# Memory keys, memory values and halo in ten pieces within the past tiles, with later transfers and later weight splits

## The chip, the cores and the metric

The kernel runs on 8 cores of one Trainium2 chip, each core with one eighth of the sequence. The time is the device time in microseconds (us) of the slowest core. Every time below comes from such runs or from one profiled execution of the kernel before.

## What is computed

The reference is one hybrid encoder layer over 4096 frames of 1024 numbers, cut here to what the change touches:

```python
proj = rms_norm(x, g_norm) @ w_in            # split into gq gk gv gz lr | sq sk sv sz | xq xz
log_a = log_sigmoid(lr @ w_a2 + b_a) / 16    # decay of the linear attention, chunks of 64
o_g = gla_chunk_causal(gq, gk, gv, log_a)    # state = g_end * state + k_dec^T v, chunk after chunk
o_s = swa_with_sinks(rope(sq), rope(sk), sv) # window of two chunks: needs the tile before, the halo
kv  = rms_norm(mem, g_mem) @ w_mem_kv        # 256 memory tokens: keys and values, 256 columns each
o_x = softmax(xq @ k^T) @ v                  # cross-attention into the memory
x   = x + concat(o_g*silu(gz), o_s*silu(sz), o_x*silu(xz)) @ w_out
```

## The kernel before, in words

A core owns four tiles of 128 frames. Its linear-attention state depends on all frames before them, so it first walks over up to 28 tiles of the past, the nearest first. After 15 of them (NEAR) a flag says whether any decay is left; in this data none is, and the rest is skipped. The work stands in three stretches.

**The opening.** Past tile 0 is projected (`past_project`, `w_pk` being the key and low-rank columns of the weights times the norm gain `gn`). Beside it PE multiplies the memory (`memT`, turned, times the gain) by the key half of `w_mem` (`memory_keys`, out 128x256, two calls), the halo tile by the key and value weights (`halo_project`, 128x272), and the memory by the value half (`memory_values`, 128x256, two calls). These are float32 products: each `mm` of them shows as two MATMULs in the trace. PE then waits for the results to be read (`MEM_VALUES`, `HALO_KV`) and only then enters the loop. VectorE (DVE) also works out the rope angles here, in some 25 small steps, and ScalarE (ACT) loads the table of sines and then that of exp and ln again.

**The loop over past tiles 1 to 14** (`for i in range(1, NEAR)`), one body on each engine:

- PE: four `past_sum(i - 1, part)` (k_dec turned times x, 12 MATMULs of 128x512), between them `past_lrT(i)` (turns the low-rank part) and `past_z(i)`; then the first half of `past_project(i + 1)`, `past_cum(i)` (running sum of the log decays), in some tiles `group_top`, and `past_project_rest(i + 1)`.
- DVE: `past_low_rank`, `past_lrT`, `past_low`, some blocks of a weight split (`split_high`, `split_low`), `past_la`, `past_mean(i + 1)`, `past_kdec`, `past_nearer`, and in every third tile the scale of the next weight group (`group_bound`, `group_scale`).
- ACT: `past_key`, `past_log` (abs, exp, ln), `past_square(i + 1)`, `past_decay`, `past_high(i + 1)`, and between them `split_beside`: the magnitudes and high halves of the weight groups KVL, SQ, GQK, XQZ, GV (three tiles for each).

PE's next `past_sum` waits for `past_kdec`, that for `past_decay`, that for `past_cum`, that for `past_la`, that for `past_log`, that for `past_z`, that for the copy of `past_lrT`. This ring and PE's own work, in whichever order the waits fall, set a tile's time.

**After the loop** PE projects the core's own tile 0 group by group (KVL, SQ, then after the flag the last four `past_sum`, GQK, XQZ, GV, GZ, SZ). Groups GZ and SZ are split here. ACT first takes the magnitudes of SZ, then copies the summed rows `g_rows` out of PSUM; DVE first takes `group_bound(SZ)`, then copies its half. PE's `state_rows` waits for all four copies (G_OUT). The room of the raw SZ weights is that of KVL and XQZ before it, so SyncE's queue issues `raw_load(SZ)` only once XQZ is split (`split_through(sp, XQZ)`). The projection KVL of tile 1 waits for the PSUM bank that `gz_out` of tile 0 frees, a DVE instruction.

**SyncE's queue** issues the transfers in the order written. Each past tile has a turned copy (`past_load_turned`, waits for the projection two tiles back) and a plain one (`past_load`, waits for `past_square` and `past_low` two tiles back), 512 KB each; the weight groups are 1 MB (KVL) or 2 MB, the memory's four parts 1 MB each. A wait in this queue holds back all that is behind it.

Lines of the profile: L1888 is `mm`, L1983 `past_lrT` on PE, L1921 `to_all`, L1260 `memory_turned`, L1295 `past_low`, L1304 `past_low_rank`, L1318 `past_la`, L1347 the last step of `past_kdec`, L1218 `split_low`, L756 `memory_rows`, L786 `magnitudes`, L892 the sines, L448 `raw_load`, L1529 the copy of `g_rows` on DVE, L1363 the gates.

Of the kernel before, what the change touches and what calls it, by code (L numbers as in the profile page):

```python
# [124 lines left out]
def build_kernel(nc, x, mem, pos, g_rows_in, w_groups, w_a2_b, g_gla, sinks, w_mem, w_out, g_final, x_past, x_past_t,  # L125
                 mem_t, w_past, core_masks, out):
    ctx = ExitStack()
    with ctx:
# [49 lines left out]
        small = sb("small", [P, 288])  # L178
# [3 lines left out]
        def column(n):  # L182
            used[0] += n
            assert used[0] <= 288
            return small[:, used[0] - n:used[0]]
# [26 lines left out]
        far_flag = column(1).bitcast(I32)  # L212
        p_lr = sb("p_lr", [P, GLA_LR])
# [54 lines left out]
        mem_in = W[:, GOFF[GZ]:GOFF[GZ] + 2 * D].rearrange("p (b d) -> p b d", b=MB)  # L268
# [74 lines left out]

        def past_ps(i):
            return (proj[0], turn[1])[i % 2][:, 0:PAST_COLS]
# [4 lines left out]
        halo_ps = kv_ps[:, 0:GCOLS[KVL]]  # L350
# [15 lines left out]
        def read_out(name, n, lag=0):  # L366
# [8 lines left out]
            mem_in_s memT_in gn_in past_top_s wa2_pos_in  # L375
# [28 lines left out]
        HALO_XT, HALO_PS, HALO_KV, HALO_ROPE_T, HALO_ROPE, HALO_K2, HALO_V, HALO_KT_PS, HALO_KT = (int(n) for n in np.cumsum([1, 1, 1, 4, 2, 1, 1, 1, 1]))  # L404

        MEM_TOP, MEM_MEAN, MEM_RS, MEM_KEYS = (int(n) for n in np.cumsum([KD, MB, MB, 2]))
        MEM_SQUARE, MEM_RS_ALL, MEM_VALUES = (int(n) for n in np.cumsum([MB, 1, MB]))
        MEM_KEYS_PS, MEM_RS_PS, MEM_VALUES_PS = (int(n) for n in np.cumsum([2, 1, MB]))
# [3 lines left out]

        proj_ps = [sem(f"proj_ps{g}") for g in range(NG)]
# [32 lines left out]
        def _(sp):  # L446
# [31 lines left out]
            sp.dma_start(wa2[0:GLA_LR + 1, :], w_a2_b).then_inc(s["wa2_pos_in"], 16)  # L478
            sp.dma_start(pos_in, pos).then_inc(s["wa2_pos_in"], 16)
            past_load_turned(1)  # L480
            sp.dma_start(memT, mem_t).then_inc(s["memT_in"], 16)
            sp.dma_start(mem_w[:, :, 0:XA_W], w_mem[:, :, 0:XA_W]).then_inc(memw_in[0], 16)
            past_load(1)
            sp.dma_start(mem_in, mem.rearrange("(b p) d -> p b d", p=P)).then_inc(s["mem_in_s"], 16)
            raw_load(KVL)
            sp.dma_start(mem_w[:, :, XA_W:2 * XA_W], w_mem[:, :, XA_W:2 * XA_W]).then_inc(memw_in[1], 16)
            for dst, source in ((gg, g_gla), (sink_b[:], sinks.partition_broadcast(P)), (masks, core_masks)):
                sp.dma_start(dst, source).then_inc(memw_in[1], 16)  # L488

            sp.wait_ge(s["halo"], HALO_XT)  # L490
            past_load_turned(2)
            raw_load(SQ)
            past_load(2)

            sp.wait_ge(s["halo"], HALO_PS)
            sp.dma_start(x_in[:, 0, :], x[0:P, :]).then_inc(x_in_s[0], 16)
            raw_load(GQK)

            for i in range(3, NEAR):
                past_load_turned(i)  # L500
                past_load(i)
                if i == 7:
                    split_through(sp, KVL)
                    raw_load(XQZ)
                if i == 10:
# [52 lines left out]
        def _(pool):  # L558
            g = nc.gpsimd
            g.memset(ident[:], 0.0).then_inc(s["misc_set"], 1)  # L560
# [10 lines left out]
            pool.wait_ge(s["misc_set"], 11)  # L571
# [39 lines left out]
            def past_pow(i):  # L611
# [3 lines left out]
                if i == 2:  # L615
                    pool.wait_ge(s["halo"], HALO_KV)
# [33 lines left out]
            for i in range(NEAR):  # L650
                if i + 1 < NEAR:
# [1743 lines left out]
```

## Time and profile before

| | us |
|---|---|
| median of 3 runs | 419.73 |
| lowest, highest | 419.37, 424.28 |
| the profiled execution | 419.22 |
| its span, slowest core (1) | 417.5 |
| spans of the 8 cores | 415.0 to 417.5 |
| mean granted TensorE clock of the cores | 0.996 to 0.999 |

The profiled execution is 1.7 us longer than its span and 0.5 us below the median of the runs. PE is busy 386.3 us of the span (93%), DVE 269.7 (65%), ACT 218.2 (52%), POOL 50.4 (12%). A timeline row gives start, length, engine, line, operation, what is written from what, a count and in brackets the idle time before it with what ended it. Matmuls overlap, so their pace is the distance of starts, not the mean length.

### The profile page before, as it was taken

How to read it: one execution, taken by the hardware profiler on the slowest of the kernel's cores; microseconds unless marked ns; L12 is line 12 of the kernel's file. 1: busy time of each engine (PE TensorE's matmuls, PEld its weight loads, DVE VectorE, ACT ScalarE, POOL GpSimd, SP SyncE). 2: the span in 40 equal slices, each digit the busy share in tenths (PEclk: the TensorE clock that was granted, in tenths of full speed). 3: DMA queues.
4: the chain of work that ended last, by engine and by line, in shares of the span. 5: the costliest groups of instructions: out<-in, count | busy, mean ns of one | idle time of the engine just before them, and what ended most of it. 6: DMA issues, size and time to landing. Idle time of an engine off the chain costs nothing.

```text
span 417.5 us, 6715 instructions; the slowest of 8 cores (415.0 to 417.5 us)
## 1 busy us (share of the span) xinstructions
PE 386.3 (93%) x2345; PEld 226.0 (54%) x2345; DVE 269.7 (65%) x679; ACT 218.2 (52%) x390; POOL 50.4 (12%) x118
## 2 busy tenths in 40 slices
PE   0997889999999899999999999999999999998993
PEld 0676555565556555476555556455654555455531
DVE  0692367878878789678627825674557478984542
ACT  1167386987778878664166743632243473632110
POOL 4111021121102110010020101110110100012000
PEclk9999999999999999999999999999999999999999
DMA  7999953484768432303022330000058021001102
GB/s 180 303 287 285 328 193 112 142 285 169 225 228 283 171 111 95 104 2 116 36 102 102 102 102 0 2 2 0 2 203 297 6 101 52 2 0 52 50 5 97
DMA packets 12201, 51.52 MB, mean 123 GB/s; under 512 B 1777, under 2 KB 3842, under 8 KB 10114
## 3 DMA queue, kind: packets, MB, share of 16 engines
q1 hardware_dynamic: 12162, 51.03, 37.1%
q8 instruction: 21, 0.34, 0.3%
q14 instruction: 18, 0.15, 0.1%
HBM read 48.92 MB, written 2.10 MB: 122 GB/s over the span
## 4 chain that ended last, share of the span: by engine, by line
PE 73%; DVE 8%; SPq 7%; issue 6%; ACT 2%; DMA 2%; DVEq 0%; POOLq 0%; POOL 0%; ACTq 0%
PE proj L1888 49%; PE score L1888 9%; PE turn L1888 4%; PE decay_ps L1888 3%; SPq L488 3%; DMA small<-core_masks 2%; PE kv_ps L1888 2%; SPq L457 2%; DVE W L1218 1%; PE turn L2274 1%; PE score L2118 1%; PE turn L1897 1%; ACT decay L850 1%; PE turn L2296 1%; DVE decay L1343 1%
## 5 line engine op out<-in xcount | busy, mean ns | idle before, releaser
L1888 PE MATMUL proj<-W,hT_hi 128*128 128x512 f16 (+1 forms) x448 | 125.7, 365 | 0.0
L1888 PE MATMUL proj<-W,hT_lo 128*128 128x512 f16 (+1 forms) x224 | 81.7, 365 | 0.0
L1888 PEld LDWEIGHTS proj<-W,hT_hi 128*128 128x128 f16 x448 | 42.3, 98 | 44.6 <-issue 3.1
L1888 PE MATMUL proj<-w_pk,hT_hi 128*128 128x272 f32 x128 | 34.9, 421 | 10.3 <-DVE w_pk L1389 10.3
L1888 PEld LDWEIGHTS proj<-w_pk,hT_hi 128*128 128x128 f32 x128 | 26.1, 206 | 16.5 <-issue 10.2
L1888 PEld LDWEIGHTS proj<-W,hT_lo 128*128 128x128 f16 x224 | 21.9, 98 | 23.2
L1888 PE MATMUL turn<-w_pk,hT_lo 128*128 128x272 f32 x112 | 28.1, 393 | 0.0
L619 POOL TENSOR_TENSOR small<-small 128x1 f32<-128x1 f32 x15 | 12.7, 847 | 120.4 <-DVE small L1287 120.4
L1888 PE MATMUL proj<-W 128*128 128x512 f16 x120 | 26.6, 379 | 0.0
L1218 DVE SCALAR_TENSOR_TENSOR W<-scratch,small,W 128x512 f16<-128x512 f32 (+1 forms) x40 | 25.8, 684 | 0.0
L1363 DVE SCALAR_TENSOR_TENSOR gates<-tanh_z,proj 128x512 f32<-128x512 f32 (+1 forms) x12 | 7.2, 598 | 25.8 <-ACT tanh_z L877 25.7
L877 ACT ACTIVATE tanh_z<-proj,small 128x512 f32<-128x512 f32 (+1 forms) x12 | 7.4, 616 | 31.1 <-PE proj L1888 30.9
L1888 PEld LDWEIGHTS turn<-w_pk,hT_lo 128*128 128x128 f32 x112 | 21.0, 190 | 4.8 <-issue 0.3
L1888 PE MATMUL score<-W,gqk 128*128 128x512 f16 x84 | 22.3, 380 | 1.0 <-issue 0.8
L808 ACT ACTIVATE tanh_z<-gates 128x1024 f16<-128x1024 f32 x15 | 15.6, 1042 | 11.7 <-DMA gates<-x_past 11.7
L786 ACT ACTIVATE W<-scratch,small 128x1365 f32<-128x1365 f32 (+3 forms) x15 | 19.8, 1318 | 0.5
L799 ACT ACTIVATE W<-scratch,small 128x512 f16<-128x512 f32 (+1 forms) x25 | 15.5, 670 | 6.9 <-DVE small L1196 6.9
L1888 PEld LDWEIGHTS proj<-W 128*128 128x128 f16 x120 | 11.5, 98 | 13.8 <-issue 0.6
L999 ACT ACTIVATE x_hi<-W 128x512 f16<-128x512 f32 x8 | 5.0, 626 | 25.6 <-DVE W L1634 19.9
L1888 PE MATMUL proj<-W,w_pk 128*128 128x512 f32 x40 | 17.9, 597 | 0.0
L1295 DVE SCALAR_TENSOR_TENSOR W<-gates,small,W 128x1024 f16<-128x1024 f32 x14 | 17.7, 1264 | 0.0
L820 ACT ACTIVATE W<-gates,small 128x1024 f16<-128x1024 f32 x14 | 16.0, 1144 | 0.7 <-POOL small L619 0.4
(336 smaller groups left out, 726.0 us busy)
## 6 DMA issues: line engine op xcount, KB each, us to landing
scratch<-w_group SPq DMA_DIRECT2D x4, 2048.0 KB, 11.6
gates<-x_past SPq DMA_DIRECT2D x15, 512.0 KB, 5.6
w_pk<-w_out SPq DMA_DIRECT2D x5, 1024.0 KB, 5.2
hT_hi<-x_past_t SPq DMA_DIRECT2D x8, 512.0 KB, 4.2
W<-w_group SPq DMA_DIRECT2D x2, 2048.0 KB, 14.9
W<-w_out SPq DMA_DIRECT2D x2, 2048.0 KB, 8.7
hT_lo<-x_past_t SPq DMA_DIRECT2D x7, 512.0 KB, 7.5
W<-w_mem SPq DMA_DIRECT2D x2, 1024.0 KB, 16.7
```

Of the source, the lines that this page charges most:

```text
L457: sp.dma_start(x_p[b], x_past[i]).then_inc(x_past_in[b], 16)
L488: sp.dma_start(dst, source).then_inc(memw_in[1], 16)
L619: g.tensor_tensor(p_rs[:, i % 2:i % 2 + 1], p_ms[:, i % 2:i % 2 + 1], minus_half[:, 0:1], ALU.pow)\
L786: a.activation(junk, raw_rooms[RAW[g][0]][:, begin:end], ACT.Abs, scale=g_top, accum_out=w_parts[:, g, part:part + 1]).then_inc(s["w_sum_s ...
L799: a.activation(w_hi(g)[:, k, :], raw(g)[:, k, :], ACT.Copy, scale=block_scale(g, k))\
L808: a.activation(square_junk, x_p[i % 2], ACT.Square, accum_out=p_ss[:, i % 2:i % 2 + 1])\
L820: a.activation(x_split[split_buf(i)][:, 0, :], x_p[i % 2], ACT.Copy, scale=p_rs[:, i % 2:i % 2 + 1])\
L877: a.activation(tanh_z[:, 0:width], ps[:, cols], ACT.Tanh, scale=unscale_half[:, g:g + 1])\
L1218: v.scalar_tensor_tensor(out=w_lo(g)[:, k, :], in0=raw(g)[:, k, :], scalar=block_scale(g, k), in1=w_hi(g)[:, k, :], op0=ALU.mult, op1=ALU. ...
L1295: v.scalar_tensor_tensor(out=buf[:, 1, :], in0=x_p[i % 2], scalar=p_rs[:, i % 2:i % 2 + 1], in1=buf[:, 0, :], op0=ALU.mult, op1=ALU.subtra ...
L1363: v.scalar_tensor_tensor(out=gates[:, n.p, at:at + width], in0=tanh_z[:, 0:width], scalar=1.0, in1=ps[:, cols], op0=ALU.add, op1=ALU.mult) ...
L1888: return t_.matmul(o, lhsT=l, rhs=r, start=first, stop=last)
```

## The change

The memory and halo products leave the opening. They become ten pieces of 8 `mm` with 128x128 results: two for the halo (tiles 1 and 2), four for the memory keys (tiles 5 to 8), four for the values (tiles 9 to 12), each between the first half of the next projection and `past_cum(i)`, in the PSUM bank that tile i's projection has left. Their readers on ACT and DVE follow at the end of the tile; the memory's other steps move into tiles 2 to 4 and 13. The weight splits begin one tile later (`divmod(i - 1, 3)`), and what no longer fits stands behind the loop. `past_low_rank(i + 1)` moves ahead of `past_nearer(i)`. In the opening ACT scales `w_pk` and then loads its two tables, DVE does the angles first, with one multiply instead of eight. The order of the transfers changes as shown; the halo's turned tile is loaded once more, into `x_in`.

```diff
@@ sync
             sp.dma_start(gn_gm, g_rows_in).then_inc(s["gn_in"], 16)
-            past_load_turned(0)
+            sp.dma_start(pos_in, pos).then_inc(s["gn_in"], 16)
...
+            past_load_turned(0)
             past_load(0)
...
+            raw_load(KVL)
+            past_load_turned(2)
+            sp.dma_start(x_in[:, 0, :], x_past_t[0]).then_inc(x_in_s[0], 16)
+            past_load(2)
+            raw_load(SQ)
+            past_load_turned(3)
+            past_load(3)
             sp.dma_start(memT, mem_t).then_inc(s["memT_in"], 16)
+            past_load_turned(4)
+            past_load(4)
+            sp.dma_start(mem_in, mem.rearrange("(b p) d -> p b d", p=P)).then_inc(s["mem_in_s"], 16)
             sp.dma_start(mem_w[:, :, 0:XA_W], w_mem[:, :, 0:XA_W]).then_inc(memw_in[0], 16)
...
+                if i == 5:
+                    raw_load(GQK)
+                    sp.wait_ge(s["halo"], HALO_V_PS)
+                    sp.dma_start(x_in[:, 0, :], x[0:P, :]).then_inc(x_in_s[0], 16)
+                if i == 6:
+                    sp.dma_start(mem_w[:, :, XA_W:2 * XA_W], w_mem[:, :, XA_W:2 * XA_W]).then_inc(memw_in[1], 16)
...
-                if i == 12:
-                    raw_load(GZ)
+            sp.wait_ge(s["mem_pe"], MEM_VALUES_PS)
+            raw_load(GZ)
             split_through(sp, XQZ)
             raw_load(SZ)
@@ scalar
-            split_high(GV, 2, HIGH_A)
-            for part in range(1, PARTS):
+            split_high(GV, 0, HIGH_A)
+            for part in range(PARTS):
                 magnitudes(GZ, part)
@@ vector
-                g, phase = divmod(i, 3)
+                g, phase = divmod(i - 1, 3)
                 last_near = i == NEAR - 1
-                past_low_rank(i)
...
+                if not last_near:
+                    past_low_rank(i + 1)
                 past_nearer(i)
                 if phase == 0:
                     group_scale(g)
+                if i == KEYS_AT - 3:
+                    memory_turned(0, KD // 2)
+                if i == KEYS_AT - 2:
+                    memory_turned(KD // 2, KD)
+                if i == KEYS_AT - 1:
+                    memory_row_scales()
+                if KEYS_AT <= i < KEYS_AT + 4:
+                    memory_keys(i)
...
-            split_low(GV, (6, 7, 0, 1, 2, 3, 4))
+            split_low(XQZ, (4,))
+            split_high(GV)
+            split_low(GV, (5, 6, 7, 0, 1, 2, 3, 4))
@@ tensor
+            def beside(i):
+
+                halo, memory = HALO_AT <= i < HALO_AT + 2, KEYS_AT <= i < VALUES_AT + 4
+                if halo or memory:
+                    pe.wait_ge(past["k"], i + 1)
+                    pe.wait_ge(past["lr"], i + 1)
+                    (halo_piece if halo else memory_piece)(i)
...
-            memory_keys(0)
             past_cum(0)
-            memory_keys(1)
-            halo_project()
-            memory_row_scales()
-            memory_values()
-
-            pe.wait_ge(s["mem_act"], MEM_VALUES)
-            pe.wait_ge(s["halo"], HALO_KV)
...
                 if i + 1 < NEAR:
                     past_project(i + 1)
+                beside(i)
                 past_cum(i)
```

How the instructions stand on PE, first in the opening of the kernel before, from the second projection to the first sums of the loop (`score<-W` are memory products, `kv_ps<-scratch,x_in` the halo, `score<-x_in,gqk` the first sum):

```order
L1888 MATMUL turn<-w_pk,hT_lo 128x272 x4
L1888 MATMUL score<-W 128x256 x8
L1888 MATMUL proj<-la,after 128x256
L1888 MATMUL score<-W 128x256 x8
L1888 MATMUL kv_ps<-scratch,x_in 128x272 x8
L1947 MATMUL decay_ps<-ident,memT_k_hi 128x128 x2
L1888 MATMUL score<-W 128x256 x16
L1888 MATMUL score<-x_in,gqk 128x512 x3
```

The same place on PE in the changed kernel, and tile 1 with the first halo piece (`turn<-scratch,x_in`):

```order
L1916 MATMUL turn<-w_pk,hT_lo 128x272 x4
L1916 MATMUL proj<-la,after 128x256
L1916 MATMUL score<-x_in,gqk 128x512 x3
L2037 MATMUL turn<-ident,p_lr 16x128
L1916 MATMUL score<-x_in,gqk 128x512 x3
L1916 MATMUL proj<-wa,lrT 128x256
L1916 MATMUL decay_ps<-x_in,gqk 128x512 x3
L1916 MATMUL kv_ps<-x_in,gqk 128x512 x3
L1916 MATMUL proj<-w_pk,hT_hi 128x272 x4
L1916 MATMUL turn<-scratch,x_in 128x128 x8
L1916 MATMUL proj<-la,after 128x256
```

All memory and halo products have left the place ahead of the first sum, and 8 `mm` of 128x128 stand ahead of the running sum of tile 1. Behind the loop, ACT of the changed kernel between the last decay and the flag (`W<-scratch x5` is the high half of GV, `W,small<-W,small` the magnitudes of GZ, `W,small<-scratch,small` those of SZ):

```order
L873 ACTIVATE decay<-proj 128x256
L825 ACTIVATE W<-scratch,small 128x512 x5
L812 ACTIVATE W,small<-W,small 128x1365 x2
L812 ACTIVATE W,small<-W,small 128x1366
L884 ACTIVATE qkv<-proj,small 128x272
L812 ACTIVATE W,small<-scratch,small 128x1365 x2
L812 ACTIVATE W,small<-scratch,small 128x1366
```

Before, three blocks of GV and two parts of GZ stood there; two blocks and one part have moved behind the loop.

## Rows read from the trace of the kernel before

**Rows 1.** Busy time by stretch: opening, loop, the core's tile 0, slowest core.
```profile
core 1: us, PE busy (x) PEld busy (x) DVE busy (x) ACT busy (x) POOL busy (x), PEclk, DMA share, GB/s
0.00:45.89 45.89, 30.83 (x120) 23.91 (x121) 20.12 (x73) 17.58 (x31) 8.88 (x30) 1.00 0.93 268
45.89:160.11 114.22, 107.70 (x469) 64.92 (x470) 89.71 (x240) 88.88 (x160) 16.93 (x33) 1.00 0.60 203
160.11:206.80 46.69, 45.94 (x283) 26.56 (x283) 35.09 (x86) 25.57 (x40) 2.45 (x7) 1.00 0.17 58
```

**Rows 2.** Timeline of PE in the opening: start, length, idle time before in brackets.
```profile
10.26 6.92 PE L1888 MATMUL proj<-w_pk,hT_hi 128*128 128x272 f32 x16 [10.26 <-DVE w_pk L1389]
...
23.19 3.69 PE L1888 MATMUL score<-W 128*128 128x256 f32 x16 [0.16 <-DVE W L1260]
...
32.30 3.91 PE L1888 MATMUL kv_ps<-scratch,x_in 128*128 128x272 f32 x16 [1.53 <-DMA scratch<-w_group]
...
38.18 7.14 PE L1888 MATMUL score<-W 128*128 128x256 f32 x32 [1.75 <-DMA small<-core_masks]
45.89 0.82 PE L1888 MATMUL score<-x_in,gqk 128*128 128x512 f16 x3 [0.57 <-ACT mem_v L769]
```

**Rows 3.** Timeline of DVE in the opening.
```profile
20.87 2.19 DVE L1260 TENSOR_SCALAR W<-W,small 128x256 f32<-128x256 f32 x8
22.97 0.42 DVE L1318 SCALAR_TENSOR_TENSOR la<-proj,la_e 128x256 f32<-128x256 f32 x1
...
30.09 1.28 DVE L1295 SCALAR_TENSOR_TENSOR x_in<-gates,small,x_in 128x1024 f16<-128x1024 f32 x1
...
32.06 0.43 DVE L1347 TENSOR_TENSOR gqk<-decay,gqk 128x256 f16<-128x256 f32 x1
```

**Rows 4.** Timeline of ACT in the opening.
```profile
29.14 1.06 ACT L756 ACTIVATE x_hi<-W 128x1024 f16<-128x1024 f32 x1 [1.40 <-DMA W<-mem]
...
33.03 1.28 ACT L892 ACT_TABLE_LOAD   x1
```

**Rows 5.** Timeline of PE, past tile 2, from its first sum to the next tile's.
```profile
55.91 0.82 PE L1888 MATMUL score<-W,gqk 128*128 128x512 f16 x3 [0.28 <-DVE gqk L1347]
...
59.35 2.00 PE L1888 MATMUL turn<-w_pk,hT_lo 128*128 128x272 f32 x8
61.19 0.59 PE L1888 MATMUL proj<-la,after 128*128 128x256 f32 x2
...
63.51 0.82 PE L1888 MATMUL score<-W,gqk 128*128 128x512 f16 x3
```

**Rows 6.** Waits of PE: line, waited for, us in total, times, longest.
```profile
PE turn L1983 <- DVE p_lr L1304: 4.5, 7, 1.1
```

**Rows 7.** Narrow products on PE (timeline), weight loads of 256-wide ones (groups by form).
```profile
177.19 1.04 PE L2099 MATMUL score<-ident,gates 128*128 128x128 f32 x8
178.06 0.60 PE L2099 MATMUL decay_ps<-ident,gates 128*128 128x128 f32 x4
...
L1888 PEld LDWEIGHTS score<-W 128*128 128x128 f32 x64 | 12.0, 190 | 4.1 <-DVE memT_k L1279 2.0 <-DVE W L1260 0.6
```

**Rows 8.** One of the 5 us stretches of the opening, columns as in rows 1.
```profile
30.00:35.00 5.00, 3.46 (x16) 2.64 (x15) 3.31 (x11) 4.53 (x9) 2.81 (x4) 1.00 0.99 301
```

**Rows 9.** Behind the loop: timeline of SyncE, ACT and DVE; time to landing of that transfer.
```profile
151.20 0.33 SPq L448 DMA_DIRECT2D scratch<-w_group  x1
DMA to landing us min/median/max: 8.5/8.5/8.5
...
165.99 1.42 ACT L786 ACTIVATE W<-scratch,small 128x1365 f32<-128x1365 f32 x1
...
162.96 4.70 DVE L1218 SCALAR_TENSOR_TENSOR W<-scratch,small,W 128x512 f16<-128x512 f32 x7
...
172.79 0.69 DVE L1529 COPY gates<-decay_ps 128x512 f32<-128x512 f32 x1
...
203.91 0.68 DVE L1363 SCALAR_TENSOR_TENSOR gates<-tanh_z,proj 128x512 f32<-128x512 f32 x1
```

More of the change, by code:

```diff
@@ L484, in _ @@
[L484 to L492, printed above, removed]
@@ L559, in _ @@
             g = nc.gpsimd
+            for j in range(ROPE_HALF):
+                g.memset(inv_freq[:, j:j + 1], float(rope_inv[j])).then_inc(s["misc_set"], 1)
             g.memset(ident[:], 0.0).then_inc(s["misc_set"], 1)
@@ L650, in _ @@
             for i in range(NEAR):
+                if i == KEYS_AT - 1:
+                    for b in range(MB):
+                        memory_pow(b)
                 if i + 1 < NEAR:
@@ L653, in _ @@
                     past_key_scale(i + 1)
[L654 to L657 removed]
+                if i == HALO_AT + 2:
                     halo_rope()
@@ L878, in project_out @@
                         .then_inc(s["tanh_s"], 1)
-            exp_ln_table()
-            past_square(0)
-            past_key(0)
-            past_log(0)
-            past_high(0)
-            past_square(1)
-            past_decay(0)
-            memory_rows()
-            past_high(1)
+            act.wait_ge(s["gn_in"], 2 * 16)
+            for k in range(KD):
+                act.wait_ge(wpk_in[k * 2 // KD], 16)
+                a.activation(w_pk[:, k, :], w_pk[:, k, :], ACT.Copy, scale=gn[:, k:k + 1]).then_inc(s["wpk_s"], 1)
             act.wait_ge(s["ang_done"], 1)
@@ L894, in _ @@
             exp_ln_table()
-            memory_row_scales()
-            for part in range(PARTS):
-                magnitudes(KVL, part)
-            act.wait_ge(s["halo"], HALO_PS)
-            act.wait_ge(past["rs"], 1)
-            a.activation(qkv[:, 1, SWA_W:SWA_W + GCOLS[KVL]], halo_ps, ACT.Copy, scale=p_rs[:, 0:1])\
-                .then_inc(s["halo"], 1)
-            memory_values()
+            past_square(0)
+            past_high(0)
+            past_log(0)
+            past_square(1)
+            past_key(0)
+            past_decay(0)
+            past_high(1)
+            for part in range(PARTS - 1):
+                magnitudes(KVL, part)
             def split_beside(i, slot):
-                g, phase = divmod(i, 3)
+                g, phase = divmod(i - 1, 3)
                 if phase == 0:
@@ L1394, in _ @@
             past_mean(0)
+            dve.wait_ge(s["misc_set"], SET)
+            dve.wait_ge(past["rs"], 1)
+            v.tensor_copy(halo_rs, p_rs[:, 0:1]).then_inc(s["halo"], 1)
             past_low_rank(0)
@@ new lines, in halo_piece @@
+            def halo_piece(i):
+                part = i - HALO_AT
+                if i == HALO_AT:
+                    pe.wait_ge(s["halo"], HALO_XT)
+                    wait_raw(pe, KVL)
+                for k in range(KD):
+                    ins = mm(beside_ps(i), halo_xT[:, k * P:(k + 1) * P], halo_w[:, k, part * SWA_KVW:(part + 1) * SWA_KVW],
+                             k == 0, k == KD - 1)
+                ins.then_inc(s["halo"], 1)
+            def beside(i):
[4 more added lines that the diff above has]
+                    (halo_piece if halo else memory_piece)(i)
```

282 lines of the change are left out of this document (142 added, 140 removed).

## The prediction

> **What bounds the kernel now.** I read the busy time by stretch first [rows 1]. Up to 45.89 us, the opening, PE works only 30.8 us, while the DMA engines are busy 93% of the time at 268 GB/s. In the loop over past tiles 1 to 14, from 45.89 to 160.11, PE works 107.7 of 114.2 us; in the core's tile 0 behind it, up to 206.80, where tile 1's first projection starts, 45.9 of 46.7 us. So PE is the bound everywhere but in the opening, and only idle PE time can be won: moving products into the loop doesn't remove them.
>
> Then I read the timeline of PE in the opening [rows 2]. The first projection (10.26 + 6.92 = 17.18) waits for DVE's scaling of `w_pk`, which waits for its transfer. Behind it stand the memory keys (twice 3.7 us, one row shown), the halo 3.91, the values 7.14, and waits of 1.5 and 1.8 us for transfers. The loop's first sum starts at 45.89 and waits last for ACT's reading of the values. DVE has the first tile's `past_la` at 22.97 but reaches `past_low` only at 30.09, behind the rope angles [rows 3].
>
> Last I read one tile of the loop that has no extra work, tile 2 [rows 5]: first sum to first sum is 63.51 - 55.91 = 7.60 us. The running sum starts at 61.19, and from it to the next tile's sum are 2.32 us, both PE's own way (the second half of the projection) and the ring over decay and `past_kdec`; tile 2's first sum waited 0.28 us for that ring's last step. The loop would take 13 x 7.60 plus some 5.4 for the last tile, which has no projection: 104.2. It takes 114.2; some 10 us are stalls, of them 4.5 in 7 waits for `past_low_rank` [rows 6], the rest later in the same tiles, where DVE is late with the low-rank copy or with `past_la`.
>
> **The opening shortened.** Out go PE's 3.7 x 2 + 3.91 + 7.14 = 18.4 us of products and their waits. What stays is the chain of past tile 0. `w_pk` now leads the queue, ahead of a 512 KB tile, so it lands 1 to 1.5 us earlier; but ACT scales it (some 0.43 us a block by its 128x272 copies), and PE needs the turned tile too, so I let the first projection end where it did, at about 17. ACT now loads the two tables, 1.28 us each [rows 4], ahead of `past_square(0)`, which makes the row scale ready at about 16.5: just in time, with 0.5 us to spare. `past_la(0)` stays at about 22.9 and takes until 24.0 with its two copies. Then `past_low` and `past_kdec` follow at once instead of at 30.09: in rows 3 they take from 30.09 to 32.06 + 0.43 = 32.49, 2.4 us. Less 0.5, because ACT takes the logs before the key: first sum at 24.0 + 2.4 - 0.5 = 25.9, 20.0 us earlier. If the row scale is late, a microsecond of it goes.
>
> **The pieces in the loop.** A piece is 8 `mm`, 16 MATMULs, of 128 columns. No row of before shows float32 products with 128 weight columns and 128 moving columns. From below: the turns of 128x128, 8 in 178.06 - 177.19 = 0.87 us, 0.109 each [rows 7], so a piece is 1.74 us. From above, if the narrower result saved nothing: 7.14/32 = 0.223 each, 3.57 us. The weight load, 190 ns [rows 7], is longer than the first value; at 190 ns a piece would be 3.04. But these loads already stand beside each other and the matmuls, since a float32 matmul of half the columns should stream in half of 0.223, 0.112. I take 0.112, 1.8 us a piece, 18 us for ten: the narrow halves cost what the wide ones did, 18.4.
>
> The Trainium skill (TensorE: Matmul & The Clock Gate, Back-to-back issue gap) says that in a stream of weight loads and matmuls each 128-column matmul takes about 81 ns, against 56 for one without its load, a factor of 1.45. Applied to 0.112 as an estimate it would make a piece 2.6 us and the time 8 us longer. Rows 7 show the turns, which also load weights each time, at 0.109 without such an addition, but their loads are shorter than those of products; I keep it as a rival.
>
> Each of the ten tiles so grows from 7.60 to 9.4. The piece stands ahead of the running sum, so the ring's 2.3 us behind it don't change, and DVE and ACT, at 89.7 and 88.9 us of 114.2 [rows 1], have more room in a longer tile. That pays back stalls. What stays of them, by tile: `past_low_rank` ahead of `past_nearer` takes away the 4.5 us, but four group scales on DVE still hold back the low-rank copy, 0.35 us each (1.4). Half of `memory_turned` in each of tiles 2 and 3 is 2.19/2 = 1.1 us [rows 3], of which 0.5 shows in each next tile (1.0). `memory_rows` is ACT's two squares of 1.06 and their sums [rows 4], 2.4 us ahead of tile 4's key and logs, a tile without a piece: 0.6 on top. Its row scales: 0.5 in tile 5, and 0.25 for two turns. `x_square` in tile 12: 0.4. `memory_bounds` in tile 13, again without a piece, 1.0 to 1.3; its tops then hold up tile 14's low rank and copy by 1.1. Group tops on PE 0.8. Together 7 us in place of 10. The loop is then 104.2 + 18.0 + 7 = 129.2, and the core's tile 0 starts at 25.9 + 129.2 = 155.1, 5.0 us earlier.
>
> **Transfers.** The queue stands behind `past_low(0)` until about 24.6 and then has 12.6 MB to bring up to past tile 6: the tiles, SQ, GQK and three memory parts. At 0.30 MB/us [rows 8] that is 42 us, so tile 6 lands at 67; its square and projection are wanted at about 66. At the opening's 268 GB/s [rows 1] it is 47 us, 71.6. I book 1 us of waiting: the gain at tile 0 is 4.0.
>
> **Behind the loop.** Two things have moved there. First, the last block of XQZ is now split behind the flag, 3.5 us after tile 0's first projection (162.96 - 160.11 = 2.85, and 0.67 for the block) [rows 9]; before, the transfer of raw SZ was issued at 151.20 and took 8.5 us [rows 9], long ready. Now it lands 3.5 + 0.1 + 8.5 = 12.1 us after that start. ACT's three magnitudes, 1.63 us each (first 1.42 row at 165.99, with its reading of the sum), end at 17.0; DVE's copies of `g_rows` start then, against 172.79 - 160.11 = 12.7 before, but PE wants them only from 17.0 on, so `state_rows` is 1.6 us late. The chain copies, GZ scale, split, SZ scale, ACT's split and table, gates of GZ is rigid: 203.91 + 0.68 - 172.79 = 31.8 us [rows 9], less 0.3 it waited for PE. The bank for tile 1's first projection is free at 17.2 + 31.5 = 48.7 to 49 instead of the 46.7 at which PE started it. That loses 2.3 us of the 4.0. Second, the extra DVE work (one split block, three high, one low: 0.7 + 1.3 + 0.7 on the 4.70 of [rows 9]) and ACT's 2.9 us lie beside PE's SQ and GQK and cost nothing by themselves; if SZ landed at once, they would set the same chain at about 14.
>
> Sum: 419.2 - 20.0 + 18.0 - 3.0 + 1.0 + 2.3 = 417.5; I take 417.3, rounding towards rival 1 below. The sum is against the profiled execution, 0.5 below the median. From tile 1 on nothing changes.
>
> **Rivals.** (1) The stalls vanish: longer tiles hide all of them and transfers are in time. The loop is 104.2 + 18 + 1, the gain 20 - 8.9 = 11.1 at tile 0 and 8.8 at the end: 410.5. For it: DVE and ACT idle 25 us each in the loop [rows 1]. Against: tiles 3, 4, 13 and 14 have no piece and get new work. (2) The weight loads set the pieces' pace: 0.16 to 0.19 us a MATMUL, 2.6 to 3.0 us a piece, 8 to 12 us more: 425 to 429. The rule of the skill named above would give the lower end. (3) The slower side: the past tiles starve. From tile 5 on, each plain and turned tile stands in one queue behind a 2 MB group and a memory part; at 268 GB/s tile 6 is 5.6 us late, and tile 7 behind another part again by 1 or 2. This decides against the change once the waiting passes 2.7 us (the 1.0 booked and the 1.7 to 1.9 won); 6 to 7 us of it give 423. (4) The change wins in the opening, but nothing at the end, as tile 0's rigid chain starts late by more than 2.3 us (raw SZ takes 12 us to land): 419 to 421.
>
> **Chances.** Forecast 0.50, rival 1 0.13, rival 2 0.12, rival 3 0.15, rival 4 0.10. The forecast's own range is 414 to 419.5. The range reaches into rivals 3 and 4, to 422, and towards rival 1, to 412.5. A measurement of this kernel tells about 2% from no change: below 410.9 (rival 1, two thirds of it) 0.09, above 428.1 (the far ends of rivals 2 and 3) 0.05, within 0.86.
>
> **What would show it.** Right: the first sum of tile 1 at 25 to 27; 128x128 products at 0.11 us; tiles of 9.4 us with a piece, 8 to 9 without; tile 0's first projection at 154 to 157; a PE wait of 1 to 2 us ahead of `state_rows` and a shorter one ahead of tile 1's first projection. Wrong: waits of PE or ACT for `x_past` transfers in tiles 3 to 7, weight loads back to back at 190 ns, a row scale that comes after the first projection, or a tile 1 that starts above 28.

## The result and the profile after

The changed kernel takes 452.37 us, the median of 5 runs (449.98 to 488.8), against 421.64 of the kernel before: 1.076 times as long, 95% interval 1.0687 to 1.0834. The forecast was 417.3, within 412.5 to 422.0. The profiled execution took 452.16, its span is 449.5 on core 5. In each of the five runs four to eight cores had a mean granted clock (the TensorE clock that the chip granted, 1.00 being 2.4 GHz) near 0.92 or lower; the spared cores, always in pairs (0 and 1, 2 and 3, ...), had spans of 413 to 424 us, where the kernel before has 415 to 418. So one number holds two things: what the change does to the order of the work, and a lower clock for a third of the execution. The prediction had only the first; later sets on three chips took them apart. A run in which no core falls to a clock of 0.81 is called clean below; none of these five is, so the 1.076 isn't the price of the order of the work, and ratios below compare clean runs where a kernel had any.

The timeline of PE in the changed kernel, core 5 (compare [rows 2, 5]):

```profile
11.50 6.92 PE L1916 MATMUL proj<-w_pk,hT_hi 128*128 128x272 f32 x16 [11.50 <-ACT w_pk L907]
...
27.19 0.85 PE L1916 MATMUL score<-x_in,gqk 128*128 128x512 f16 x3 [1.79 <-DVE gqk L1374]
...
33.15 2.76 PE L1916 MATMUL proj<-w_pk,hT_hi 128*128 128x272 f32 x8
35.74 1.95 PE L1916 MATMUL turn<-scratch,x_in 128*128 128x128 f32 x16
37.53 0.60 PE L1916 MATMUL proj<-la,after 128*128 128x256 f32 x2
...
76.49 0.82 PE L1916 MATMUL score<-W,gqk 128*128 128x512 f16 x3
85.86 0.82 PE L1916 MATMUL score<-W,gqk 128*128 128x512 f16 x3
...
157.66 0.39 PE L1916 MATMUL proj<-W,hT_hi 128*128 128x272 f16 x2
...
171.19 2.72 PE L1916 MATMUL score<-W,gqk 128*128 128x512 f16 x6 [5.20 <-issue]
```

The first sum stands at 27.19, not at 45.89. A piece takes 37.53 - 35.74 = 1.79 us, a tile with one 85.86 - 76.49 = 9.37. But eight MATMULs of the projection take 2.76 us at 33.15 where they took 2.00 [rows 5], and behind the loop PE stands idle for 5.20 us ahead of the last tile's sums, waiting for nothing but "issue". These sums stand right behind the branch on the far flag.

What SyncE and ACT did there, and DVE behind them (core 5):

```profile
161.26 0.33 SPq L465 DMA_DIRECT2D scratch<-w_group  x1
...
172.52 1.43 ACT L812 ACTIVATE W<-scratch,small 128x1365 f32<-128x1365 f32 x1 [6.31 <-DMA scratch<-w_group]
...
177.36 0.16 DVE L1205 TENSOR_REDUCE small<-small 128x1 f32<-128x4 f32 x1 [8.71 <-ACT W L812]
```

Raw SZ was issued 10 us later than in [rows 9] and took 11.2 us to land, not 8.5; DVE waited 8.71 us for ACT's magnitudes of it. PE's idle time falls into that transfer. The stretches of core 5 behind the loop, columns as in [rows 1]:

```profile
160.00:165.00 5.00, 5.00 (x29) 2.57 (x27) 4.93 (x11) 4.77 (x7) 0.00 (x0) 1.00 0.45 120
165.00:170.00 5.00, 0.99 (x5) 0.26 (x3) 3.65 (x8) 1.22 (x3) 0.00 (x0) 0.85 0.83 301
170.00:175.00 5.00, 3.81 (x10) 1.41 (x11) 0.00 (x0) 2.36 (x3) 0.00 (x0) 0.60 0.04 11
...
200.00:300.00 100.00, 100.00 (x615) 51.85 (x614) 47.46 (x121) 39.46 (x63) 8.23 (x20) 0.81 0.16 59
300.00:340.00 40.00, 40.00 (x267) 22.27 (x265) 18.30 (x47) 9.20 (x21) 5.22 (x12) 0.81 0.06 18
340.00:400.00 60.00, 59.95 (x408) 31.25 (x407) 44.54 (x87) 29.62 (x51) 3.28 (x6) 1.00 0.29 103
```

The granted clock (the number ahead of the DMA share) is below 1.00 already in the idle time (0.85 from 165 to 170), falls to a half (1.2 GHz) for some 3 us behind it, then stands at 0.81 until 341. On cores 4 to 7 the 0.81 begins at 166 to 167 us, within PE's wait; on cores 0 to 3 only at 176 to 180, behind the half clock. PE is busy from 175 to 341 and so did up to 166 x 0.19 = 32 us less than at 1.00. The spared cores of the same kernel, at 413 to 424 us, say that some 25 to 30 us of it reach the end; the rest of the difference is the change's own. The Trainium skill (TensorE: Matmul & The Clock Gate, Part 1, Seeing it yourself) names a limiter on peak current that takes a whole die to 13/16 of the clock, 0.8125, while three of its cores or more run dense matmuls. The trace agrees with that level and not with the rest: it was pairs of cores here and not whole dies, it ended while PE was as busy as before, and 59 of 91 later runs of the kernel before never showed it.

### The profile page after: what moved, and what is told of

It is laid out like the page before. It is cut to its first block, busy times and chain, and to the rows that moved or that the text cites. A ratio compares the mean times of both kernels' runs of the same rounds, so it can differ in the third digit from the quotient of the medians.

```text
span 449.5 us, 6902 instructions; the slowest of 8 cores (443.1 to 449.5 us)
## 1 busy us (share of the span) xinstructions
PE 417.7 (93%) x2425; PEld 241.7 (54%) x2425; DVE 266.4 (59%) x666; ACT 221.8 (49%) x401; POOL 48.1 (11%) x126
## 4 chain that ended last, share of the span: by engine, by line
PE 82%; issue 6%; DVE 6%; ACT 3%; DMA 1%; DVEq 0%; SPq 0%; POOLq 0%; POOL 0%; ACTq 0%
PE proj L1916 56%; PE score L1916 7%; PE turn L1916 7%; PE decay_ps L1916 4%; PE kv_ps L1916 2%; DMA w_pk<-w_past 1%; PE turn L2313 1%; PE score L2157 1%; PE turn L1925 1%; ACT w_pk L907 1%; PE turn L2335 1%; ACT W L812 1%; DVE la_rows L1360 0%; PE turn L2224 0%; DVE W L1677 0%
## 5 line engine op out<-in xcount | busy, mean ns | idle before, releaser
L1916 PE MATMUL proj<-W,hT_hi 128*128 128x512 f16 (+1 forms) x448 | 142.6, 406 | 0.0
L1916 PE MATMUL proj<-W,hT_lo 128*128 128x512 f16 (+1 forms) x224 | 91.0, 406 | 0.0
L1916 PEld LDWEIGHTS proj<-W,hT_hi 128*128 128x128 f16 x448 | 45.9, 106 | 55.1 <-issue 43.9
L1916 PEld LDWEIGHTS proj<-W,hT_lo 128*128 128x128 f16 x224 | 23.8, 106 | 28.8 <-issue 22.8
L1916 PE MATMUL proj<-W 128*128 128x512 f16 (+1 forms) x184 | 34.4, 343 | 0.0
L1916 PE MATMUL score<-W,gqk 128*128 128x512 f16 x84 | 23.2, 397 | 5.2 <-issue 5.2
L1916 PEld LDWEIGHTS proj<-W 128*128 128x128 f16 (+1 forms) x184 | 19.3, 131 | 14.1 <-issue 0.6
L1370 DVE TENSOR_TENSOR decay<-gqk,decay 128x256 f32<-128x256 f32 x15 | 6.4, 425 | 28.3 <-ACT decay L873 28.3
L873 ACT ACTIVATE decay<-proj 128x256 f32<-128x256 f32 x15 | 5.8, 384 | 23.3 <-PE proj L1916 23.3
```

Source lines behind the costliest of these rows:

```text
L873: a.activation(decay[:], cum_ps, ACT.Exp).then_inc(q["dec"], 1)
L1370: v.tensor_tensor(decay[:], k_p[:, i % 2, :], decay[:], ALU.mult).then_inc(q["kdec"], 1)
L1916: return t_.matmul(o, lhsT=l, rhs=r, start=first, stop=last)
```

## The experiments

**Theory A**: the late load fills the DMA queues when PE's sequencer fetches the code behind the branch; PE stands idle, and this idle time brings the lower clocks. **Rival B**: the denser loop, with the pieces in it, brings the 0.81 by itself.

**First set (chip 1; the kernel before 419.5 us clean, 12 of its 17 runs with cores at 0.81).**

```
e1, in the changed kernel          e2, in the kernel before
+if i == NEAR - 2:                  +sp.wait_ge(s["far_known"], 1)
+    split_low(XQZ, (4,))            raw_load(SZ)
...
-split_low(XQZ, (4,))
```

> The changed kernel with one edit: the split of group XQZ, and with it the issue of the 2 MB load of group SZ, goes back into past tile 13, so that the load is issued near 151 us as in the kernel before and not at 161.3. Theory A (the late load fills the DMA queues just when TensorE's sequencer fetches the code behind the flag's branch; the engine then stands idle for 5.2 us, its clock falls, and the restart ends in 160 us at a granted clock of 0.81): TensorE's wait ahead of the score MATMULs of the own tile is again under 1.5 us, the granted clock stays near 1.00 behind the loop, and the time is 413 to 420 us. Rival B (the denser TensorE stretch of the loop, with the memory and halo pieces in it, is what lowers the clock): the wait shrinks but the clock is still 0.81 from about 175 us, time 443 to 450 us. Rival C (the wait is due to the code fetch alone, wherever the load stands): the wait stays at 5 us, time near 452 us.

Measured: 419.68 us median, ratio 0.9966 (0.9938 to 0.9994). PE's wait at the branch is 0.81 us at most. Core 5:

```profile
166.75 1.46 PE L1917 MATMUL score<-W,gqk 128*128 128x512 f16 x6 [0.81 <-issue]
```

7 of 12 runs were clean, with 418.4 to 420.2 us. The late load was the stall, so A's first half and its number hold; 5 runs of 12 with one pair at 0.81 (438.7 to 442.2) it had not foreseen.

> The kernel before with one edit: the load of SZ waits until the core's flag of the last far tile is known (about 160 us), so that it is issued some 9 us later than in the kernel before. Nothing of the memory and halo pieces is in it. Theory A: TensorE idles near 5 us behind the loop and the granted clock falls to 0.81 for 150 us or more, time 440 to 455 us. Rival B: the wait for the weights costs 2 to 5 us and the clock stays at 1.00, time 421 to 426 us.

Measured: 440.9 us median, one clean run with 423.25, spared cores at 417 to 424. PE's wait at the branch is 2.7 to 3.7 us (0.4 to 0.9 in the kernel before), without a piece in the kernel. In the profiled run two cores had the 0.81 from 41 us on, long before the branch, and of the others most had the half clock at 170 us, but none the 0.81. The stall is the load's, the 0.81 isn't simply the stall's.

```
e3, in the changed kernel, behind project(SQ, Tile(0, 0))     e4, in the kernel before, past tile 9
+for _ in range(26):                                          +pe.wait_ge(s["misc_set"], 37)
+    mm(turn[1][:], hT_hi[:, 0, 0:P], w_hi(SQ)[:, 0, :],      (GpSimd: 26 small memsets that count it)
+       True, True)
```

> The changed kernel with 26 extra MATMULs of 128x128 by 512 columns (5.6 us at full clock) between the own tile's SQ projection and the branch on the flag; their sums are overwritten and not read. The load stays late. Theory A, its second half (it is the idle TensorE that sets the clock going down): TensorE's idle stretch shrinks below 1.5 us or is gone, the clock stays at 1.00, and the time is 416 to 424 us. Rival (the late load does not act through the idle, or the clock falls of itself after the loop): 0.81 from about 178 us on, 450 to 458 us. If the idle of 5 us stays behind the extra MATMULs, the code fetch starts only once the engine gets there, and the time is 455 to 460 us.

Measured: clean 422.9 to 426.3 us in 5 of 9 runs; ratio 1.0099 (1.0043 to 1.0155). The wait behind the extra MATMULs is 1.8 to 2.0 us on four cores and 0.5 to 0.8 on the others, and the granted clock stays at 1.00 there. Idle time and half clock go together; 5.8 us of extra work cost what they saved. Why up to 2.0 us remain on cores whose load had landed before is open. 4 of the 9 runs had the 0.81.

> The kernel before with one edit: at past tile 9 TensorE waits until GpSimd has written a small scratch tile 26 times, about 4 to 6 us of idle time in the middle of the loop over past tiles, near 105 us. Theory A in its wide form (any idle stretch of 5 us in front of dense work starts the lower clock): granted clock 0.50 for some 3 us, then 0.81 or lower in the rest of the loop and maybe behind it, 430 us or more. Its narrow form (the three-core load that follows the opening or the flag has to be there at the same time on all cores): the pause costs its own 5 us and up to 3 us at half clock, time 426 to 430 us. Rival (idle time has nothing to do with it): 424 to 426 us.

Measured: 442.97 us, all 6 runs with one to three pairs at 0.81; in the profiled run that pair had it from 42 us, ahead of the pause. The spared cores waited 5.4 us, had the half clock for 3 to 7 us and then 1.00, and took 421 to 428 us: the narrow form. An idle stretch in the loop brings the half clock, not the 0.81.

**Second set (chip 2; the kernel before 420.9 us clean, 4 of 17 runs with 0.81).**

> The changed kernel, unaltered, on the chip and in the rounds of the three kernels beside it, so that they can be compared with it and not only with the kernel before. Theory A (idle of 3 to 5 us at the flag's branch, then a stretch at half clock, then 0.81 for about 150 us): 446 to 452 us in most runs, with two to eight cores at a mean granted clock of 0.92, and the cores that are spared at 413 to 420 us. Rival (the 0.81 was a matter of the chip that the first runs fell on): no more runs with throttled cores here than the kernel before has, and 418 to 422 us else.

Measured: the unaltered changed kernel took 425.0 us median, ratio 1.0098 (1.0063 to 1.0134), one run of six with cores at 0.81. The rival expected no more throttled runs than before, and that holds; the clean time is 3 us above its 418 to 422. Its profile has the same idle time at the branch (3 to 4 us) and the same half clock (for 3 us, on two cores for 6 to 7), and no 0.81 behind it.

```
e6, in the changed kernel                e5 = e1, and ahead of the first sum:
+sp.wait_ge(proj_ps[SQ], 1)              +for k in range(8):
 raw_load(SZ)                            +    mm(g_banks[3][:, 0:PAST_COLS], ident[:],
                                         +       w_pk[:, k, :], True, True)
```

> The changed kernel with the 2 MB load of SZ held back even more, until TensorE has finished the SQ projection and stands at the branch. Theory A (the code behind the branch is fetched through the DMA queues and waits behind the load that is already in them): the wait at the branch falls to 0.5 to 1.5 us although the load is later, and the wait for the weights appears further on, ahead of the row scale of SZ, with 4 to 7 us. Rival (TensorE's wait at the branch is for something that the load itself delivers, or for another engine): it grows to 10 us or more.

Measured: 431.49 us, ratio 1.0225 (1.0184 to 1.0265), one run of 4 with 0.81. The timelines of SyncE and PE on core 0:

```profile
167.33 0.33 SPq L465 DMA_DIRECT2D scratch<-w_group  x1
...
168.35 1.46 PE L1917 MATMUL score<-W,gqk 128*128 128x512 f16 x6 [1.10 <-issue]
182.39 0.45 PE L1950 MATMUL turn<-ident,small 128*128 128x128 f32 x1 [6.00 <-DVE small L1206]
```

The load is 5.4 us later still than in the changed kernel beside it (161.90 on core 0), and the wait at the branch falls from 3 to 4 us to 0.4 to 2.0; the time then goes at the row scale of SZ, 4.6 to 7.0 us. So it isn't the load's data that PE misses at the branch but, as it seems, something that is slow to pass while the transfer runs; e3's remaining 2.0 us, behind a landed load, don't follow from that. The profile lists packets of two instruction queues in that stretch beside the load; that they are PE's code fits all of this, and is argued, not shown.

> The changed kernel with the split of XQZ back in past tile 13 (the load is early and the branch's wait short), and with an artificial wait of TensorE in the place of the one that was taken away: behind the SQ projection it waits until GpSimd has written a scratch tile 26 times, 4 to 6 us. Theory A (idle time of this length at this place is enough for the lower clocks): half clock for some 3.5 us, and 0.81 from about 176 us in most runs, 446 to 455 us. Rival (it takes the late load itself, or its power, and not the idle time): the pause costs its own 5 us and the half clock 3 us, 424 to 430 us, with throttled cores no oftener than with the early load alone.

This is e1 with a wait of PE behind the SQ projection, for 26 small memsets on GpSimd. Measured: 433.89 us median, ratio 1.0297 (1.026 to 1.0333). The wait came out at 9.5 to 10.1 us, twice what was meant; on core 0 the granted clock was 0.50 from 172 us, within the wait, to 182, some 3 us behind its end; one run of seven had the 0.81. With the longest idle time of all, that speaks against A's second half on this chip, where 4 of 17 runs of the kernel before had the 0.81 too.

> The changed kernel with the split of group XQZ back in past tile 13, and with 8 extra MATMULs of 128x128 by 272 columns (2.0 us) on TensorE ahead of the first sum, where it waits 1.79 us for DVE; their sums are overwritten by the first real one. Theory A: with TensorE busy there, past tile 1 no longer runs at half clock (12.7 us in the changed kernel against 9.5), so that each core is up to 3 us shorter than with the early load alone where that one had the half clock: 413 to 417 us where no core is at 0.81. Rival (the opening's half clock is unrelated to this wait, or it costs nothing at the end): 418 to 420 us.

Measured: 420.24 us, ratio 0.9971 (0.9949 to 0.9993), none of 12 runs with 0.81. The half clock in past tile 1 is gone. It brought no more than e1 did on chip 1, though: five of the eight cores wait 1.6 to 2.9 us near 71 us for the turned tile 7. That led to **Theory D**: three separate stalls. The timeline of SyncE in the changed kernel (third set, core 5), and PE at the same time:

```profile
60.15 6.84 SPq L522 DMA_DIRECT2D small<-g_gla  x1
...
68.47 0.78 SPq L487 DMA_DIRECT2D hT_lo<-x_past_t  x1
...
70.24 2.10 PE L1916 MATMUL proj<-w_pk,hT_hi 128*128 128x272 f32 x8 [1.66 <-DMA hT_hi<-x_past_t]
...
170.82 2.72 PE L1916 MATMUL score<-W,gqk 128*128 128x512 f16 x6 [4.80 <-issue]
```

The issue of one small load holds SyncE for 6.84 us, and the tiles' loads stand behind it.

**Third set (chip 2; the kernel before 420.6 us clean, 9 of 35 with 0.81).** e8 is e5 with the small loads at past tile 8; e9 has only that edit, e10 only the extra MATMULs.

```
 if i == 6:
     sp.dma_start(mem_w[:, :, XA_W:2 * XA_W], ...)
+if i == 8:
     for dst, source in ((gg, g_gla), (sink_b[:], ...), (masks, core_masks)):
         sp.dma_start(dst, source).then_inc(memw_in[1], 16)
-if i == 8:
     split_through(sp, KVL)
```

> The changed kernel, unaltered, once more beside its variants. In its first runs two to eight cores were at 0.81 for about 150 us in each, in the second set only in one of six. If the lower clock is a matter of the chip, this set shows it often or seldom whatever the variant; where no core is throttled, 423 to 427 us as in the second set, 1.0% over the kernel before.

> The changed kernel with three edits: the split of XQZ back in past tile 13; 8 extra MATMULs (2.0 us) ahead of the first sum; and the three small loads (g_gla, sinks, core_masks) issued at past tile 8 and not at 6, where the issue of the first of them held SP for 4 to 7 us, so that the turned tile 7 came late and TensorE waited 1.5 to 3.4 us near 71 us on about half of the cores. Theory D (three separate stalls make up what the change was expected to bring and didn't): no wait over 1 us near 71 us, no stretch at half clock there, and the slowest core 2 to 4 us shorter than with the first two edits alone: 415 to 418 us, 0.985 to 0.993 of the kernel before. Rival (the issue blocks at tile 8 as well and x of tile 9 is late): 419 to 421 us as without it.

> The changed kernel with one edit: the three small loads at past tile 8 and not at 6. Theory D: the wait near 71 us is gone, the rest stays (half clock in past tile 1, 3 to 5 us of idle time at the branch): 421 to 424 us where no core is at 0.81, 1 to 3 us under the changed kernel beside it. Rival: no difference.

> The changed kernel with one edit: 8 extra MATMULs (2.0 us) ahead of the first sum, so that TensorE does not stand idle for 1.8 us there. Theory D: past tile 1 runs at full clock on every core, the rest stays: 1 to 3 us under the changed kernel beside it, 421 to 424 us where no core is at 0.81. Rival (what the opening gives is eaten by the wait for the turned tile 7 or at the branch): 424 to 426 us.

Measured, the median of all runs, and the ratio to the kernel before:

| kernel | us | ratio | runs with 0.81 |
|---|---|---|---|
| changed | 423.97 | 1.0047 (1.0008 to 1.0085) | 4 of 12 |
| small loads later | 423.35 | 1.0052 (1.0018 to 1.0087) | 1 of 10 |
| opening filled | 422.1 | 1.0025 (0.9995 to 1.0055) | 1 of 10 |
| all three mends | 417.05 | 0.9919 (0.9891 to 0.9948) | 0 of 12 |

Alone, the small loads bring nothing and the filling about 1 us, less than the intervals tell apart. With the early load in place, the filling adds nothing that shows (0.9966 on chip 1, 0.9971 on chip 2) and the small loads half a per cent, 2 us (0.9971 and 0.9919, chip 2 in two sets). That a gap closed ahead of a late load is paid back at the branch would explain the first line; it was only argued. The kernel with three mends is 0.8% under the kernel before on this chip. Its timelines of SyncE and PE, core 5, to be laid beside the lines above:

```profile
25.58 3.83 PE L1917 MATMUL kv_ps<-w_pk,ident 128*128 128x272 f32 x16
29.25 0.81 PE L1917 MATMUL score<-x_in,gqk 128*128 128x512 f16 x3
...
32.68 2.00 PE L1917 MATMUL proj<-w_pk,hT_hi 128*128 128x272 f32 x8
...
78.69 0.43 SPq L523 DMA_DIRECT2D small<-g_gla  x1
...
153.30 0.33 SPq L465 DMA_DIRECT2D scratch<-w_group  x1
...
166.49 1.46 PE L1917 MATMUL score<-W,gqk 128*128 128x512 f16 x6 [0.52 <-issue]
171.11 0.16 DVE L1205 TENSOR_REDUCE small<-small 128x1 f32<-128x4 f32 x1 [3.11 <-ACT W L812]
```

The extra MATMULs were 16, not 8, and took 3.83 us: the first sum is 2.0 us later than in the changed kernel beside it (27.23), but tile 2's only 0.4 (38.67 and 38.29), because tile 1 runs at full clock. Half of them would do; that wasn't tried. At tile 8 the small load's issue takes 0.43 us.

**Fourth set (chip 3; the kernel before 419.3 us clean, 3 of 11 with 0.81).** e11 is the changed kernel with the filling and the small loads at tile 8, the load of SZ left late; e12 is e1, e8b is e8.

> The changed kernel, unaltered. If the stall at the branch is what brings the 0.81, it has throttled cores in more of its runs than the two kernels without the stall beside it; if the chip does, about as many as they and the kernel before have. Runs without throttled cores: 422 to 427 us.

> The changed kernel with the extra MATMULs ahead of the first sum and with the three small loads at past tile 8, the load of SZ left late as the change has it. Against the kernel with all three mends (417.1 us) it shows the late load's price by itself: the wait at the branch grows from 0.4 to 0.9 us to 3 to 5 us, and some 3 us of half clock cost another 1.5 to 2 us, so 420 to 423 us where no core is at 0.81. If the prediction's price of 2.3 us for the late load was right in size, 419 to 420 us.

> The changed kernel with the load of SZ early (split of XQZ in past tile 13) and nothing else, beside the changed kernel itself. Where no core is throttled: 418 to 421 us, 3 to 5 us under it. Throttled runs behind the loop: fewer than in the changed kernel if the stall brings them.

> All three mends together, once more: 416 to 418 us, 0.988 to 0.995 of the kernel before, and seldom a run with throttled cores (none of 12 in its first set, where the kernel before had 9 of 35).

| kernel | us | runs with 0.81 | pairs of cores in them |
|---|---|---|---|
| changed | 448.89 | 7 of 7 | 16 of 28 |
| late load alone (e11) | 449.7 | 6 of 6 | 23 of 24 |
| early load (e12) | 444.19 | 5 of 7 | 6 of 28 |
| three mends (e8b) | 443.68 | 8 of 8 | 16 of 32 |

Here the expected times of the clean cases were not seen but in two runs of e12 (418.0, 419.7). The kernel with three mends is slower than the kernel before on this chip, 1.0578 times (1.0515 to 1.0641), and so its expected 0.988 to 0.995 missed. Core 0 of e8b, which has no stall at the branch, and its spared core 4, by stretch:

```profile
160.00:163.00 3.00, 3.00 (x16) 1.35 (x15) 3.00 (x7) 2.88 (x4) 0.00 (x0) 1.00 0.19 79
163.00:164.00 1.00, 1.00 (x6) 0.48 (x5) 1.00 (x3) 0.89 (x3) 0.00 (x0) 0.91 0.06 16
164.00:165.00 1.00, 1.00 (x6) 0.39 (x4) 1.00 (x3) 1.00 (x2) 0.00 (x0) 0.81 0.00 0
...
200.00:300.00 100.00, 100.00 (x609) 51.59 (x607) 46.76 (x120) 39.92 (x63) 9.48 (x22) 0.81 0.12 43
325.00:400.00 75.00, 74.95 (x504) 39.46 (x503) 54.72 (x115) 33.85 (x59) 7.79 (x17) 1.00 0.25 92
...
200.00:300.00 100.00, 100.00 (x784) 57.22 (x782) 53.56 (x134) 45.02 (x78) 11.50 (x26) 1.00 0.13 43
```

The 0.81 begins in the middle of the own tile's SQ projection, with PE busy before and after it, while core 4 works through that time at 1.00: 784 matmul records in 200 to 300 us against 609. In the profiled runs of the changed kernel and of e11 on this chip it begins at 164 us too, on several cores while PE still works and on the others at the start of its wait. So the 0.81 comes without the idle time: theory A's second half, as the cause of it, falls. A stall at the branch goes with more throttled pairs on this chip (23 of 24 and 16 of 28, against 16 of 32 and 6 of 28), but filling the other gaps does so too.

**Fifth set (chip 1 again; the kernel before 420.0 us clean, 4 of 11 with 0.81).** e13 is e8 with a wait of PE for four small writes at past tile 12 (it came to 0.85 us, near 135 us); e8c is e8.

> The kernel with the three mends, and a wait of TensorE for four small writes of GpSimd (1 to 2 us) at past tile 12, near 127 us, such as the kernel before has at 137 us. If the loop without gaps is what brings the 0.81 behind it, fewer runs and fewer pairs of cores have it than in the kernel beside it without the wait (half or less). If it's something at the loop's end, as many. The wait itself costs 1 to 2 us: 417 to 420 us where no core is throttled.

> The three mends without the wait, as the other's partner on the same chip. 416.4 to 418 us where no core is throttled, 443 to 445 us else; in its earlier sets none of 12 runs was throttled on one chip and 8 of 8 on another.

Measured: with the wait 418.68 us, one run of 6 with a pair at 0.81, ratio 0.9971 (0.9929 to 1.0014); without it 417.2, none of 6, 0.9942 (0.99 to 0.9984). In clean runs the two differ by 1 us, within their intervals. Against the early load alone on this chip (0.9966) the three mends bring 0.2% more, and no more than the intervals allow. In e8c's profile three of the eight cores still wait 2.1 to 2.2 us for the turned tile 7 near 70 us, in those of e8 and e8b none over 0.8: moving the small loads makes this wait rarer and does not end it. On a chip that hardly throttles the mended kernel the question is not decided. Open stays what brings the 0.81 on some chips in every run of the changed kernels and in few of the kernel before; rival B is neither shown nor refuted.

## Why the prediction was wrong

Two steps failed: the constant clock that the sum took for granted, and the late load, whose path and price were both wrong. What came of each step, in the order of the prediction:

- **The opening.** The mechanism was right, and the first sum came at 27.2 for 25.9. The 1.3 us are the first projection's, which the prediction let end where it did: it starts at 11.50 and not at 10.26 [rows 2], because it waits for ACT's scaling of `w_pk` and on some cores for the turned tile. Missed as well: behind waits of 0.43 and 1.79 us for DVE, PE runs at half clock on most cores, for 3 us on some and for 6 to 7 on others, such as core 5 of the first profile; past tile 1 took up to 3 us longer there. Core 5 in the third set, columns as in [rows 1]:

```profile
25.00:30.00 5.00, 3.22 (x9) 0.92 (x8) 3.62 (x8) 3.72 (x9) 1.68 (x2) 0.72 0.56 164
```

- **The pieces.** 1.79 us for 1.8. Neither weight loads at 190 ns (rival 2) nor the factor of 1.45 from the Trainium skill (TensorE: Matmul & The Clock Gate, Back-to-back issue gap) appear. Tiles of 9.4 us as written; PE's waits for the low rank shrank from 4.5 us to 0.3 in the changed kernel's list of waits.
- **Transfers.** One microsecond was booked by counting bytes. What came was 1.1 to 3.4 us near 71 us on two to four of the cores, where the issue of a small load held SyncE for 4 to 9 us. With that load later the wait is rarer (e8c still has it on three cores), so part of it is the full queue, as rival 3 said; it never came to the 6 to 7 us of that rival.
- **The gain at tile 0.** The core that starts tile 0 last does so at 160.11 in the kernel before, and at 158.16, 159.97 and 157.83 in three profiles of the changed one: 0.1 to 2.3 us earlier, not 4.0. The late first projection, the half clock in past tile 1 and the wait near 71 us are what is missing.
- **Behind the loop: the step of the order of the work that failed.** The prediction priced the late load at 2.3 us, by the way of ACT's magnitudes, DVE's copies, `state_rows` and a late bank for tile 1. It had no wait of PE at the branch. The load landed 8.3 to 11.2 us after its issue, not far from the 8.5 booked, but while it ran PE stood at the branch for 3 to 5 us, with the half clock behind that. The two later waits that the prediction named as signs did not come: in the changed kernel of the third set PE waits for nothing from the branch to tile 1. Where tile 1's first projection starts, on core 5 of that set, in the changed kernel and in the one with three mends:

```profile
209.82 0.40 PE L1916 MATMUL proj<-W,hT_hi 128*128 128x272 f16 x2
203.93 0.40 PE L1917 MATMUL proj<-W,hT_hi 128*128 128x272 f16 x2
```

Tile 0 starts there at 157.67 and 157.63, so it takes 52.2 and 46.3 us; the prediction had 49.0 with the late load. (Its 46.7 for the kernel before is 46.5: tile 1's first projection starts at 206.64 on core 1, not at 206.80.) Over all cores at full clock tile 0 takes 49.0 to 52.2 us with the late load, and 46.2 to 46.7 in the kernel before and with the early load, on chip 3 side by side too (r2 and e12): 3 to 6 us, not 2.3. DVE's bound of SZ comes at 171.11 with the early load and at 176.76 with the late one in the third set, and the spans are 414.8 and 420.6. Rival 4 came nearest to the mechanism, but even it has 2 to 4 us too few: clean runs of the changed kernel take 422 to 427 us.
- **"From tile 1 on nothing changes": the larger miss.** It holds at full clock, where every core of both kernels takes 210.8 to 211.1 us from tile 1's first projection to its end. With the 0.81 it takes 229 to 233, and tile 0 is longer as well. The profile of before shows 1.00 all through, and a constant clock was taken for granted; no term, no rival and no part of the chance stood for it. It is most of the distance between 417.3 and 452.37. Whether the change brings the lower clock stays open: in the first comparison all 5 runs of the changed kernel had it and, by their times of 419.4 to 424.3 us, none of the 5 before; on chip 2 it was 5 of 18 against 13 of 52, no more than before; on chip 3 it was 7 of 7 against 3 of 11.
- The claim that 20 us less opening buys little at the end was sound; the sign then hung on 2 us, and three small stalls took 6.

## What to carry to other kernels

When an edit shifts a large transfer, look at what else happens at its new time: PE's branch waited for 3 to 5 us beside one here, and the issue of a small load behind two others took 4 to 9. A stall of PE costs more than itself where half clock follows: behind 1.8 us of waiting 3 to 7 us at half clock, an estimated 1.5 to 3.5 us of work. Unread products in the gap kept the clock up, but brought 1 us at most. For a kernel on all cores, compare spans and clocks core by core and on more than one chip, before a time is put down to an edit: the same mended kernel was 0.8% faster than the kernel before on one chip and 5.8% slower on another, where all its runs had the 0.81.

## What the hardware did unexpectedly

- On three chips the granted clock fell to 0.81 on pairs of cores, for some 157 to 175 us, then rose to 1.00 with PE as busy as before. With the loop of the kernel before (e2, e4) it began at 41 to 42 us, and runs of that kernel with it took 17 us more; in the changed kernels it began at 164 to 180 us in all profiles but one (55 us), and cost 20 to 30.
- How often depended on the chip: the three mends had it in 0 of 18 runs on two chips and in 8 of 8 on the third; the kernel before in 32 of 91 over all sets.
- An idle stretch of PE of 1.8 us, just behind a shorter one, was followed on most cores by half clock for 3 us or for 6 to 7, and in one of 10 us the clock fell within the stretch and rose 3 us behind it. The length of a wait alone doesn't tell: in the kernel before, waits of up to 2.45 us near 36 us had no half clock behind them.
- The issue of `g_gla` on SyncE took 0.43 us at past tile 8 and 3.7 to 9.4 us just behind large transfers at past tile 6 (7.7 to 10.0 in the opening of the kernel before).
